# Block sums with seven products for the second FFN's up projections, and its modulation columns under down projections

**Profiler page.** How to read it: one execution, slowest core, us unless ns; L and a number is a source line. 1 busy time by engine, 2 the same in 40 slices (tenths; PEclk the granted TensorE clock), 3 DMA queues, 4 the chain that set the end, 5 groups by cost and what they waited for, 6 DMA issues and landing times.

```text
span 1886.8 us, 25847 instructions
## 1 busy us (share of the span) xinstructions
PE 1862.9 (99%) x9870; PEld 1543.9 (82%) x9870; DVE 1019.3 (54%) x1430; ACT 798.2 (42%) x1054; POOL 809.0 (43%) x292
## 2 busy tenths in 40 slices
PE   9999999999999999999999999999999998999999
PEld 6877788878888887656788888888998887989997
DVE  6455524676504653876666236637755567615640
ACT  6455343443323335455532222234267453524541
POOL 3322323434344445412444443444386346545643
PEclk9999999999999999999999999999999999999999
DMA  5221112445435533201354245432321221223322
GB/s 219 72 75 68 68 56 78 179 154 203 150 106 211 190 122 136 106 23 67 142 212 167 92 180 205 151 103 98 111 80 64 105 90 67 100 93 113 109 99 91
DMA packets 46522, 224.21 MB, mean 119 GB/s; under 512 B 4944, under 2 KB 9296, under 8 KB 31840
## 3 DMA queue, kind: packets, MB, share of 16 engines
q1 hardware_dynamic: 32896, 173.94, 26.1%
q10 hardware_dynamic: 13536, 49.03, 6.9%
HBM read 220.81 MB, written 2.13 MB: 118 GB/s over the span
## 4 chain that ended last, share of the span: by engine, by line
PE 84%; DVE 5%; issue 4%; POOL 4%; ACT 2%; DMA 1%; SPq 0%; ACTq 0%; POOLq 0%; DVEq 0%
PE pairs L568 30%; PE pairs L609 18%; PE pairs L983 9%; PE pairs L1502 4%; PE pairs L647 3%; PE pairs L546 2%; PE pairs L1270 2%; PE pairs L600 2%; PE pairs L1282 2%; POOL arena L2484 2%; PE pairs L438 1%; POOL wl L2737 1%; DMA raw<-in_w 1%; PE pairs L636 1%; PE aux L2102 1%
## 5 line engine op out<-in xcount | busy, mean ns | idle before, releaser
L2737 POOL TENSOR_TENSOR wl<-raw,wh 128x2048 fp32r<-128x2048 f32 (+2 forms) x141 | 570.2, 4044 | 812.0 <-ACT wh L530 812.0
L530 ACT ACTIVATE wh<-raw 128x2048 fp32r<-128x2048 f32 x154 | 294.3, 1911 | 288.6 <-PE pairs L609 197.0
L568 PE MATMUL pairs<-xh,wh 128*128 128x512 f32 x848 | 330.4, 390 | 3.9 <-POOL wl L2737 2.4
L568 PE MATMUL pairs<-xh,wl 128*128 128x512 f32 x848 | 329.9, 389 | 0.0
L568 PE MATMUL pairs<-xl,wh 128*128 128x512 f32 x848 | 329.9, 389 | 0.0
L609 PE MATMUL pairs<-zl,wh 128*128 128x512 f32 x518 | 201.5, 389 | 0.0
L609 PE MATMUL pairs<-zh,wh 128*128 128x512 f32 x518 | 201.5, 389 | 0.0
L609 PE MATMUL pairs<-zh,wl 128*128 128x512 f32 x518 | 201.5, 389 | 0.0
L568 PEld LDWEIGHTS pairs<-xh,wh 128*128 128x128 f32 x848 | 159.2, 188 | 38.1 <-POOL wl L2737 2.6
L1209 DVE SCALAR_TENSOR_TENSOR arena<-arena,cond_row 128x1024 f32<-128x1024 f32 x96 | 188.7, 1997 | 0.0
L568 PEld LDWEIGHTS pairs<-xl,wh 128*128 128x128 f32 x848 | 159.2, 188 | 33.1
(11 more groups left out here) (425 smaller groups left out, 3876.0 us busy)
## 6 DMA issues: line engine op xcount, KB each, us to landing
raw<-in_w SPq DMA_DIRECT2D x113, 1024.0 KB, 4.9
arena<-in_ada ACTq DMA_DIRECT2D x88, 512.0 KB, 5.9
raw<-in_w SPq DMA_DIRECT2D x48, 704.0 KB, 4.0
raw<-in_w SPq DMA_DIRECT2D x12, 512.0 KB, 3.7
arena<-in_ada SPq DMA_DIRECT2D x8, 512.0 KB, 5.1
arena<-mx_rows SPq DMA_DIRECT2D x16, 256.0 KB, 3.5
h<-in_xT SPq DMA_DIRECT2D x4, 512.0 KB, 9.3
outT<-h SPq DMA_DIRECT2D x8, 256.0 KB, 5.2
```

Of the source, the lines that this page charges most:

```text
L530: a.activation(wh[:, slot, :], raw[:, slot, :], ACT.Copy).then_inc(hi_done, 1)
L568: mm = p.matmul(pairs[:, 2 * slot + m, :], w[:, slot, at:at + P], src[part][:, k, :], start=(k == 0 and w is wh and part == 0), stop=(k == ...
L2737: g.tensor_tensor(wl[:, slot, 0:w], raw[:, slot, 0:w], wh[:, slot, 0:w].bitcast(F), ALU.subtract).then_inc(lo_done, 1)
```

**Timings so far.**

| | before |
| --- | --- |
| median of 3 runs | 1887.98 us (1887.87 to 1888.03) |
| profiled execution, its time | 1888.56 us |
| profiled execution, its span | 1886.8 us |
| TensorE busy | 1862.9 us (99%) |
| VectorE busy | 1019.3 us (54%) |
| ScalarE busy | 798.2 us (42%) |
| GpSimd busy | 809.0 us (43%) |
| granted TensorE clock, mean | 0.998 |
| DMA | 224.21 MB, mean 119 GB/s |

**Computes.**

```python
def first_block(x, ...):
    h = x + mixing_sublayer(rms_norm(x, norm_mix_g[0]), ...)
    h = h + conv_ffn(rms_norm(h, norm_ffn_g[0]), ...)     # FFN 1
    return rms_norm(h, norm_final_g)

def swiglu(h, w1, w3, w2):
    return (jax.nn.silu(h @ w1) * (h @ w3)) @ w2

def second_block(x, c, ...):
    cond = jax.nn.silu(c)
    for layer in range(2):
        mod = cond @ ada_w[layer] + ada_b[layer]           # 48 columns of 128
        sh1, sc1, g1, sh2, sc2, g2 = jnp.split(mod, 6, axis=-1)
        h = modulate(rms_norm_2(x), sh1, sc1)
        y = pool_attention_mixer(h, ...) if layer == 0 else mlstm_mixer(h, ...)
        x = x + g1[:, None, :] * y
        h = modulate(rms_norm_2(x), sh2, sc2)
        x = x + g2[:, None, :] * swiglu(h, ffn_w1[layer], ffn_w3[layer], ffn_w2[layer])   # FFN 2, FFN 3
    return x
```

**Modification.** The change makes chunks 5 to 10 of e_up0 and all 11 of e_up1 by block sums too, as in the third FFN; both FFNs now run one function for each engine (`pair_act`, `pair_dve`). The modulation columns move: 22 under up0, 16 under down0, 22 under up1, 4 under out and 4 under att_out, 4 under e_up0 (its first two chunks), 14 under e_down0 (seven chunks) and 10 under e_down1 (five chunks). The last 16 columns of the second layer are finished after the norm n_o1 (`mod_rest_dve`). The weight sums S3 and S4 are held in other tiles, as `cond_row` is still in use. In the input sums, the low half of the first tokens goes to a PSUM tile, so that the differences have one operand in PSUM; the difference of the shifts is taken ahead of the norm (`x_shift_dve`); and the rounding of the input sums is placed otherwise among the weight roundings on ScalarE and GpSimd.

```diff
-SUMMED = {"o_up0": 5, "o_up1": 0}
+SUMMED = {"e_up0": 5, "e_up1": 0, "o_up0": 5, "o_up1": 0}
...
             def body(c, slot, l):
                 if not (KIND[stage] == "D" and is_static(l) and l == 0):
                     hi_part(a, c + 1, 1 - slot)
+                if KIND[stage] == "D" and stage in ADA_OF and not (is_static(l) and l + 1 >= ADA_OF[stage][2]):
+                    if not norm and is_static(l) and l == 1:
+                        ada_load(a, stage, 1 - slot, 0)
+                        ada_load(a, stage, slot, 1)
+                    ada_load(a, stage, 1 - slot, l + 1)
...
@@ -720,7 +736,7 @@
                 if KIND[stage] == "D":
                     v.wait_ge(mm_done, c + 1)
                     add(l, pairs[:, 2 * slot:2 * slot + 1, :]).then_inc(drained, 1)
-                    if stage in ADA_OF:
+                    if stage in ADA_OF and not (is_static(l) and l >= ADA_OF[stage][2]):
                         ada_dve(v, stage, slot, l)
...
+        def pair_act(a, x):
+            up0, down0, up1 = f"{x}_up0", f"{x}_down0", f"{x}_up1"
+            norm_act(a, SUM_NORM[x], mid=lambda: up_open_act(a, up0))
+            c0, c1 = C0[up0], C0[up1]
+            tail_act(a, up0, c0, 1)
+            step_act(a, up0, c0 + 2)
+            x_sums_act(a, x, 0)
+            hi_part(a, c0 + 4, c0 % 2)
+            x_sums_act(a, x, 1)
+            step_act(a, up0, c0 + 3, ahead=False)
+            for i in range(2, 4):
+                x_sums_act(a, x, i)
+            for c in range(c0 + 4, c0 + HALF + 1):
+                step_act(a, up0, c)
+            def down(c, slot, l):
+                hi_part(a, c + 1, 1 - slot)
+                if down0 in ADA_OF:
+                    ada_load(a, down0, 1 - slot, l + 1)
+            if down0 in ADA_OF:
+                a.wait_ge(mm_done, C0[down0])
+                for l in range(2):
+                    ada_load(a, down0, (C0[down0] + l) % 2, l)
+            chunk_loop(a, down0, down, lo=1, hi=KT - 2)
+            hi_part(a, c1 - 1, (c1 - 1) % 2)
+            sum_turn_act(a, c1)
+            step_act(a, up1, c1 - 1, before=False)
+            step_act(a, up1, c1, before=False)
+            for c in range(c1 + 1, c1 + HALF + 1):
+                step_act(a, up1, c)
+            hi_only(a, f"{x}_down1")
...
+        def pair_dve(v, x):
+            up0, down0, up1 = f"{x}_up0", f"{x}_down0", f"{x}_up1"
+            gate = gate_col("eo".index(x), 40)
+            c0, c1 = C0[up0], C0[up1]
+            up_dve(v, up0, hi=1)
+            tail_dve(v, up0, c0 + 1, 0)
+            tail_dve(v, up0, c0 + 1, 1)
+            if up0 in ADA_OF:
+                ada_dve(v, up0, (c0 + 1) % 2, 1)
+            for i in range(2):
+                x_sums_dve(v, x, i)
+            for c in range(c0 + 3, c0 + HALF + 1):
+                step_dve(v, up0, c)
+                if c == c0 + 3:
+                    for i in range(2, 4):
+                        x_sums_dve(v, x, i)
+            drain_residual(v, down0, gate, hi=KT - 1)
+            step_dve(v, up1, c1 - 1, before=False)
+            drain_residual(v, down0, gate, lo=KT - 1)
+            step_dve(v, up1, c1, before=False)
+            for c in range(c1 + 1, c1 + HALF + 1):
+                step_dve(v, up1, c)
+            if x == "e":
+                mod_dve(v, 1)
+                v.wait_ge(mod_done, 4)
+            drain_residual(v, f"{x}_down1", gate)
...
         S12 = aux[:, 0:2, :]
         A21 = aux[:, 2, :]
-        S34 = cond_row[:, :].rearrange("p (a n) -> p a n", a=2)
+        def s34(c, n):
+            free = (C0[group_of(c) + "_up0"] + SUMMED[group_of(c) + "_up0"]) % 2
+            return (LNV, ACTV[:, free, :])[n]
...
-        def x_sums_dve(v, name, i):
+        def x_shift_dve(v, name):
+            v.tensor_tensor(dsh[:, :], shift_at(name, 4, 4), shift_at(name, 0, 4), ALU.subtract).then_inc(xt_n, 1)
+        def x_sums_dve(v, group, i):
+            name, n = SUM_NORM[group], xt_i(group, i)
             first, second = slice(0, 256), slice(256, 512)
-            if i == 0:
-                v.tensor_tensor(dsh[:, :], shift_at(name, 4, 4), shift_at(name, 0, 4), ALU.subtract).then_inc(xt_n, 1)
-            v.wait_ge(xt_n, xt_at(i) + 1)
-            for j in range(2):
-                v.scalar_tensor_tensor((LNV, XN[:, 1, :])[j], h[:, i + 4 * j, :], gain_at(name, i + 4 * j), RSTD_PS,
-                                       ALU.mult, ALU.mult).then_inc(xt_n, 1)
-            v.wait_ge(xt_n, xt_at(i) + 3)
+            low1, low2, high = aux[:, 1, first], LNV[:, second], XN[:, 1, :]
+            v.wait_ge(xt_n, xt_at(n))
+            for dst, k, at in ((low1, i, first), (low2, i, second), (high, i + 4, slice(0, 512))):
+                v.scalar_tensor_tensor(dst, h[:, k, at], gain_at(name, k), RSTD_PS[:, at], ALU.mult, ALU.mult
+                                       ).then_inc(xt_n, 1)
+            v.wait_ge(xt_n, xt_at(n) + 3)
             if i == 3:
-                v.wait_ge(xt_lo, SEM0 + 1)
-            t = T_SUM[i]
-            low, high = LNV, XN[:, 1, :]
-            v.tensor_tensor(t[:, 0, :], low[:, second], low[:, first], ALU.subtract).then_inc(xt_n, 1)
-            v.scalar_tensor_tensor(t[:, 2, :], high[:, second], dsh[:, i:i + 1], low[:, second], ALU.add, ALU.subtract
+                v.wait_ge(xt_lo, SEM0 + n - 2)
+            t = t_sum(group, i)
+            v.tensor_tensor(t[:, 0, :], low2, low1, ALU.subtract).then_inc(xt_n, 1)
+            v.scalar_tensor_tensor(t[:, 2, :], high[:, second], dsh[:, i:i + 1], low2, ALU.add, ALU.subtract
                                    ).then_inc(xt_n, 1)
-            v.wait_ge(xt_n, xt_at(i) + 5)
+            v.wait_ge(xt_n, xt_at(n) + 4)
             v.scalar_tensor_tensor(t[:, 1, :], high[:, second], shift_at(name, i + 4), t[:, 0, :], ALU.add, ALU.subtract
                                    ).then_inc(xt_n, 1)
-            v.wait_ge(xt_n, xt_at(i) + 6)
+            v.wait_ge(xt_n, xt_at(n) + 6)
             v.scalar_tensor_tensor(t[:, 3, :], high[:, first], shift_at(name, i + 4), t[:, 1, :], ALU.add, ALU.subtract
                                    ).then_inc(xt_n, 1)
-        def x_sums_act(a, i):
-            a.wait_ge(xt_n, xt_at(i) + 7)
-            a.activation(xt[:, 0, i, :, :], T_SUM[i], ACT.Copy).then_inc(xt_hi, 1)
...
-        ada_raw = arena[:, 10:18, :].rearrange("p (s x) b -> p s (x b)", s=ADA_SLOTS)
+        def ada_raw(stage, at):
+            tile = (0 if stage == "e_down0" else 10) + 2 * at
+            return arena[:, tile:tile + 2, :].rearrange("p x b -> p (x b)")
         mod_raw = mod[:, :, :].rearrange("p a b -> p (a b)")
-        ADA_OF = {"out": (0, 1), "up0": (4, 2), "up1": (4 + 2 * HALF, 2), "att_out": (ADA_M, 1),
-                  "e_up0": (ADA_M + 4, 2), "e_up1": (ADA_M + 4 + 2 * HALF, 2)}
+        ADA_PLAN = [("out", 0, 1, 4), ("up0", 4, 2, HALF), ("down0", ADA_M, 2, KT), ("up1", 4 + 2 * HALF, 2, HALF),
+                    ("att_out", ADA_M + 16, 1, 4), ("e_up0", ADA_M + 20, 2, 2), ("e_down0", ADA_M + 24, 2, 7),
+                    ("e_down1", ADA_M + 38, 2, 5)]
+        ADA_OF, ADA_Q = {}, 0
+        for ada_stage, ada_col, ada_each, ada_n in ADA_PLAN:
+            ADA_OF[ada_stage] = (ada_col, ada_each, ada_n, ADA_Q)
+            ADA_Q += ada_each * ada_n
+        ADA_SCALES = ADA_OF["e_down1"][3]
...
+        def mod_rest_dve(v):
+            v.wait_ge(ada_done, ADA_Q)
+            v.wait_ge(mod_done, 4)
+            v.tensor_tensor(mod[:, 1, 32:48], mod[:, 1, 32:48], pc("ada_b", 80, 16), ALU.add).then_inc(mod_done, 1)
+            v.wait_ge(mod_done, 5)
+            v.tensor_scalar(mod[:, 1, 32:40], mod[:, 1, 32:40], 1.0, None, ALU.add).then_inc(mod_done, 1)
+            v.wait_ge(mod_done, 6)
...
-                elif stage == "o_up0":
-                    for at in (3, 4):
-                        chunk_loop(g, stage, body, lo=0 if at == 3 else at, hi=at + 1)
-                        for i in range(2):
-                            x_sums_gpsimd(g, 2 * (at - 3) + i)
+                elif stage in ("e_up0", "o_up0"):
+                    chunk_loop(g, stage, body, hi=4)
+                    x_sums_gpsimd(g, stage[0], 0)
+                    chunk_loop(g, stage, body, lo=4, hi=5)
+                    for i in range(1, 4):
+                        x_sums_gpsimd(g, stage[0], i)
                     for c in range(C0[stage] + SUMMED[stage], end_of(stage)):
                         sum_raw_gpsimd(g, c)
                         sum_34_gpsimd(g, c)
-                elif stage == "o_up1":
+                elif stage in ("e_up1", "o_up1"):
...
```

More of the change, by code:

```diff
@@ L690, in body @@
                     tile_act(a, norm, l * 2 + 1, 1)
+            if KIND[stage] == "D" and stage in ADA_OF:
+                if stage == "e_down1":
+                    a.wait_ge(mm_done, C0[stage])
+                if norm:
+                    ada_first(a, stage)
             if norm:
                 chunk_loop(a, stage, body, hi=3)
```

(126 more changed lines are left out.)

17 lines of the change are left out of this document (8 added, 9 removed).

**Predicted.** TensorE was taken to bound the kernel: 1888.0 - 22.4 (14.8 from 17 chunks, 7.6 at the third FFN's entry) + 4 (1 and 3 in the second FFN) = 1869.6 us, 1863 to 1877 in 8 of 10 cases.

**After the run.**

| | before | after |
| --- | --- | --- |
| median | 1887.99 us (1887.87 to 1888.03, 4 runs) | 1876.58 us (1875.09 to 1876.79, 4 runs) |
| profiled execution, its time | 1888.56 us | 1876.79 us |
| profiled execution, its span | 1886.8 us | 1874.7 us |
| TensorE busy | 1862.9 us | 1849.3 us |
| VectorE busy | 1019.3 us | 1075.3 us |

What follows compares the result with a forecast made beforehand.

Steps and rivals of the forecast that it cites:

- those 22.4: Whole kernel: ideal gain of 22.4 us, 14.8 us of TensorE time plus 7.6 us at the third FFN's start.
- 14.8 us from TensorE's own work: Second FFN's up projections: 17 more chunks in summed form, each 0.87 us shorter on TensorE, 14.8 us less.
- 7.6 us from the third FFN's entry: Start of third FFN: 4.5 us of TensorE idle time and 3.1 us from its lower clock all go.
- 1 us charged for the second FFN's first entry: e_up0: modulation columns behind the first two up chunks push the input sums about 4 us later; 1 us back.
- 3 us charged for its second entry: e_up1: seventh pair (4.0 us) ahead of the weight sums makes low halves about 3 us late; 3 us back.
- The rival, modulation loads that crowd the weight loads: Down chunks: 8.9 us instead of 7.5 at 198 GB/s, 28 us back over 20 chunks, 1893 us; slower: 0.03.
- the sum: Whole kernel: 1888.0 us less 22.4 us of gains plus 4 us of charges, 1869.6 us.

**Why the prediction was right in direction and 7 us too hopeful.**

The main cause of the measured outcome: 17 more up chunks run at 10.01 us instead of 10.88, and the stall at the entry of the third FFN's block sums is gone; about 9.4 us of those 22.4 were given back where VectorE and GpSimd come late at the two entries of the second FFN, nearly two thirds of it (5.9 us) because a pair of modulation reductions stands on VectorE ahead of the weight sums of the second up projection.

- **14.8 us from TensorE's own work: right.** The prediction took 0.87 us for each of 17 chunks. With the pair of reductions ahead of them moved one stage later, the 11 chunks of the second up projection took 110.14 us, to the hundredth what the third FFN's take, so the 9.5 us of those chunks is there in full. The first up projection's 480 products in a row took 57.45 us, against 57.46 us in the third FFN.
- **7.6 us from the third FFN's entry: right, 7.2 us measured.** A kernel with the new input sums in the third FFN alone had a span 7.3 us below that of before. TensorE's idle time there fell from 4.5 to 0.8 us and the clock stayed at 1.00, where it had been 0.50 and 0.79. Part of it is the PSUM operand: with that one operand back in SBUF the first difference of each input sum took 2.24 us in the median instead of 0.42, and the third FFN lost 2.4 us again, the second 3.9. The remaining 4.8 us of the third FFN go with the rest of the edit there, the new order and the early shift difference above all; these were not tried apart. The shift difference took 3.50 us in the chain of waits before and 0.15 us in the third FFN after.
- **1 us charged for the second FFN's first entry: too small, 3.4 us measured** (5.2 us less expected from six chunks, 1.8 found). The mechanism was right in part: with the four reductions of the first two chunks shortened to 64 of 1024 elements, 1.5 us came back. Of the other 1.9 us, 0.8 are a wait of TensorE for VectorE at the entry that the third FFN has too, and 0.4 a wait in the first chunk, for norm tiles that come late. Ahead of that norm stands the shift difference, put there by the change, which took 4.57 us here; that it causes the wait is read from the order of events and not shown by a run. The last 0.7 us stay open.
- **3 us charged for its second entry: too small, 6.0 us measured** (9.5 us less expected, 3.6 found). This is the step that failed most. The place and the mechanism were right: the seventh pair of modulation reductions under the down projection stands ahead of the weight sums, TensorE idles, then its clock is lower. The size was not. TensorE idled 3.9 us, 0.9 more than the 3 us that were charged. Its clock was then 0.72 for 6 us, another 1.7 us; the prediction named this, but its 3 us are no more than the time by which it had the weight sums late. The remaining 0.4 us is not placed. The prediction gave the pair twice the mean of a reduction, 4.0 us, and it took 5.6. The mean of 2.00 us describes few of the reductions. Before the change 58 of the 96 took 1.21 or 1.22 us, 17 took 1.84 to 2.00, 4 took 3.13 to 3.26, and 17 took 4.50 to 4.52 us. In this pair the second one came 0.17 us after GpSimd had begun a 3.61 us operation, and took 4.51 us. With the pair moved one stage later, all work done, the kernel took 1870.74 us and that stretch 170.01 us instead of 175.95.
- **The rival, modulation loads that crowd the weight loads: rightly held unlikely.** Under the down projection the rate rose to 229 GB/s at 0.68 of the DMA engines, above the 198 GB/s at which the rival capped it, and TensorE was busy in all of the 53 us measured there. With every load kept and only the pair's reductions shortened, the eight down chunks took 59.86 us (59.84 before) and the whole 5.9 us came back. (The rival's 1893 us leaves out the 4 us charged for the two entries; with them it is 1897.6 us.)
- **Not in the sum: 0.5 us in the mLSTM mixer.** TensorE waits once there where it had not. The changed kernel finishes the last 16 columns on VectorE in that place, which may be why. The waits of TensorE in the changed kernel between 1275 and 1525 us (who waited for whom, us, times, longest), of which the second was there before:

```profile
PE pairs L579 <- DVE arena L2419: 0.6, 1, 0.6
PE pairs L2650 <- DVE arena L2734: 0.6, 1, 0.6
```

No run takes this one apart.

The reason behind both the held reductions and the PSUM operand is one. The Trainium skill, page "SBUF — State Buffer", section "SBUF: two separate sides", says that VectorE with two SBUF inputs and a GpSimd operation that reads SBUF contend for a shared port pair, "an exclusive lock, not a bandwidth split", that goes to the one that starts first. This case's trace agrees: of two equal reductions the one that came 0.17 us after GpSimd's start took 4.51 us and the other 1.21 us. The same page's section "Who interferes with whom" says that a VectorE instruction with at most one SBUF input, outside the two-port modes, does not contend with GpSimd; here too the trace agrees, 0.42 us in all eight cases with a PSUM operand, against a median of 2.24 us without.

**What to carry to other kernels.**

When work is moved under another stage "because its engine has time there", look at what stands behind it in the same queue at the stage's end: the last piece before a hand-over delays the next stage whole, while the same piece a stage later cost nothing here (5.9 us against 0). Cost such a piece not by its mean but by its shortest and longest times, free and held by the other engine, and see which one the place will give; here a mean of 2.00 us came from pieces of 1.21 and up to 4.5 us. Put a price on the lower clock behind an idle time as well: here it was 1.7 us on top of 3.9 us. A PSUM operand in place of one of two SBUF inputs took a VectorE operation out of GpSimd's way, 0.42 us against 2.24.

**What the runs showed of the hardware that was not expected.**

A VectorE operation on 128 x 4 elements can be the longest of its stretch. The shift difference, two SBUF inputs, has these durations in the changed kernel (ns minimum, median, maximum of its two instances):

```profile
L1257 DVE TENSOR_TENSOR dsh<-mod x2: 154/2360/4567, 923.6 to 1526.5; 128x4 f32<-128x4 f32 x2
```

The size is the same, 154 ns in the third FFN and 4567 ns in the second. The long one began at 923.59 us, 0.43 us after a GpSimd rounding of 4.96 us, and ended within 0.1 us of it. GpSimd loses too when it is second. In the changed kernel a 128 x 1408 rounding on GpSimd began 0.02 us after a reduction on VectorE and took 4.28 us:

```profile
1086.98 4.28 POOL L2868 TENSOR_TENSOR wl<-raw,wh 128x1408 fp32r<-128x1408 f32 x1 [3.27 <-ACT wh L530]
```

In the same stage of the kernel before, which has no reductions there, this rounding took 3.22 us in the mean of 7. And a short idle time does not fix what the clock does next. With 1.5 us of idle time in the 9 us from 981 us the granted clock of the changed kernel was 1.00. With 1.4 us in the same stretch of the kernel whose seventh pair of reductions was shortened, it was 0.81: the clock stood at 0.50, the lower of its two levels (1.2 of 2.4 GHz), from 984 to 986 us, and the norm and first up projection took 1.5 us longer. The two kernels differ only in work that comes later. Each is seen in one profiled execution, and why they differ is open.
